# Products of constants without a reader, put in front of TensorE's longer waits in a four-layer decoder kernel

**Profile.** The page is one execution under the profiler, slowest core; times in us unless marked ns, Lnnn a source line. Parts: engine busy times, 40 slices in busy tenths (PEclk is TensorE's granted clock), DMA queues, the critical chain, the costliest instruction groups (busy, mean ns, idle before and its releaser), DMA issues.

```text
span 2480.4 us, 29019 instructions
## 1 busy us (share of the span) xinstructions
PE 2269.9 (92%) x11286; PEld 1047.4 (42%) x11286; DVE 1273.3 (51%) x2489; ACT 1221.3 (49%) x2102; POOL 238.2 (10%) x323
## 2 busy tenths in 40 slices
PE   6989999999899999899999899969996999879984
PEld 2334653444343444344444446533333444343332
DVE  5456655445545556777654584652115736552213
ACT  6534555666547666566665664531115664331112
POOL 0000000000000420000000000112221002111231
PEclk9999999999999999999999999979997999779997
DMA  5220002222232210222223131439973220328996
GB/s 191 85 96 9 1 34 79 108 101 78 81 108 85 103 68 35 93 98 98 81 94 115 73 99 52 188 140 376 401 285 142 102 102 1 154 101 317 393 413 235
DMA packets 68105, 335.86 MB, mean 135 GB/s; under 512 B 12104, under 2 KB 12392, under 8 KB 53760
## 3 DMA queue, kind: packets, MB, share of 16 engines
q1 hardware_dynamic: 50800, 266.11, 28.2%
q0 software_dynamic: 17168, 67.90, 7.2%
HBM read 370.64 MB, written 23.07 MB: 159 GB/s over the span
## 4 chain that ended last, share of the span: by engine, by line
PE 78%; DVE 10%; ACT 6%; issue 3%; DMA 2%; POOL 0%; DVEq 0%; SPq 0%; POOLq 0%; ACTq 0%
PE PB L375 11%; PE PB L376 11%; PE PB L377 11%; PE PB L3166 9%; PE PB L3190 4%; PE PB L1642 3%; PE PB L1643 3%; PE PB L1644 3%; PE PB L394 2%; PE PB L395 2%; PE PB L396 2%; DVE WS L313 2%; ACT junk L254 1%; PE PB L3153 1%; DMA T<-moe_x,small 1%
## 5 line engine op out<-in xcount | busy, mean ns | idle before, releaser
L375 PE MATMUL PB<-AS,WS 128*128 128x512 f16 x1416 | 544.5, 385 | 41.0 <-DVE AS L445 16.4
L376 PE MATMUL PB<-AS,WS 128*128 128x512 f16 x1416 | 544.0, 384 | 0.0
L377 PE MATMUL PB<-AS,WS 128*128 128x512 f16 x1416 | 543.4, 384 | 0.0
L313 DVE SCALAR_TENSOR_TENSOR WS<-raw,sc,WS 128x1024 f16<-128x1024 f32 (+3 forms) x288 | 324.7, 1188 | 92.4 <-ACT WS L300 92.4
L300 ACT ACTIVATE WS<-raw,sc 128x1024 f16<-128x1024 f32 (+3 forms) x288 | 284.3, 1056 | 63.9 <-DVE sc L280 63.9
L254 ACT ACTIVATE junk<-raw 128x1024 f16<-128x1024 f32 (+3 forms) x288 | 280.5, 974 | 9.0 <-ACT junk L423 0.4
L3166 PE MATMUL PB<-T 128*64 128x512 f32 x768 | 234.6, 614 | 14.9 <-issue 12.2
L375 PEld LDWEIGHTS PB<-AS,WS 128*128 128x128 f16 x1416 | 139.5, 99 | 232.9 <-issue 26.7
L377 PEld LDWEIGHTS PB<-AS,WS 128*128 128x128 f16 x1416 | 140.1, 99 | 172.1 <-issue 8.8
L376 PEld LDWEIGHTS PB<-AS,WS 128*128 128x128 f16 x1416 | 139.6, 99 | 165.9 <-issue 8.0
L3251 ACT ACTIVATE T<-PB 128x256 f32<-128x256 f32 x32 | 12.3, 383 | 290.8 <-PE PB L3166 290.8
(11 more groups left out here) (612 smaller groups left out, 3440.8 us busy)
## 6 DMA issues: line engine op xcount, KB each, us to landing
T<-in_moe_up SPq DMA_DIRECT2D x26, 2048.0 KB
raw<-in_w_up SPq DMA_DIRECT2D x22, 2048.0 KB, 7.8
T<-in_moe_down SPq DMA_DIRECT2D x26, 1024.0 KB
raw<-in_w_down SPq DMA_DIRECT2D x16, 1408.0 KB, 5.9
raw<-in_w_in_even SPq DMA_DIRECT2D x8, 2048.0 KB, 7.9
raw<-in_w_in_odd SPq DMA_DIRECT2D x8, 2048.0 KB, 7.8
moe_y<-X SPq DMA_DIRECT2D x32, 512.0 KB
WS<-in_moe_up SPq DMA_DIRECT2D x6, 2048.0 KB
```

Of the source, the lines that this page charges most:

```text
L313: e.scalar_tensor_tensor(lo[q], raw[q], s, hi[q], MUL, SUB).then_inc(*k.s("dve_split").up("lo", i, q))
L375: e.matmul(bank, wh[:, q, c, :], act.hi[c], start=c == 0, stop=False)
L376: e.matmul(bank, wh[:, q, c, :], act.lo[c], start=False, stop=False)
L377: m = e.matmul(bank, wl[:, q, c, :], act.hi[c], start=False, stop=c == kt - 1)
```

**Timings so far.**

| what | value |
|---|---|
| time, median of 3 runs | 2481.73 us (2478.76 to 2481.98) |
| the profiled execution's own time | 2482.16 us |
| its span | 2480.4 us |
| TensorE (PE) busy | 2269.9 us, 92% of the span |
| VectorE (DVE) busy | 1273.3 us, 51% |
| ScalarE (ACT) busy | 1221.3 us, 49% |
| chain that ended last, by engine | PE 78%, DVE 10%, ACT 6%, issue 3%, DMA 2% |
| granted clock of TensorE, mean of the execution | 0.955 of full speed |
| DMA | 335.86 MB, mean 135 GB/s |

**Reference program.**

```python
def first_block(x, ...):
    for layer in range(2):
        h = _rmsnorm(x, mix_norm[layer])
        x = x + mixer(h @ w_in) @ w_out          # MLA + retention, then GLA
        x = x + _conv_ffn(x, ffn_norm[layer], w_up[layer], conv_w, conv_b, w_down[layer])
    return x

def second_block(x, ...):
    h = x
    for layer in range(2):
        mix = fox_s5_mixer(h, ...) if layer == 0 else mlstm_mixer(h, ...)   # ends with @ w_out
        h = layer_norm(DN_ALPHA * h + mix, ln_g[layer, 0], ln_b[layer, 0])
        h = layer_norm(DN_ALPHA * h + hier_moe(h, ...), ln_g[layer, 1], ln_b[layer, 1])
    return h

def reference(x, ...):
    return second_block(first_block(x, ...), ...)
```

**Patch.** A new function issues float32 products of the constant tile of ones (128x128 by 128x128) into a PSUM bank whose next real product starts anew; nothing reads what it leaves there. It is called at these places: 30 products after the first norm's sums; 15 and 17 before the first tile of the output projections of the first and the last mixer; 13 after the sums of squares at the end of the three projections that are followed by an RMS norm; 10 before the first tile of each feed-forward's way down and 6 before its late part; 20 before the second block; in each experts' stage 8 and 18 before the first gathered rows are used, 16 after the first sum at its end, and 5 between its four groups of transposes. Three waits are new too: TensorE waits for the seventh output tile of the second feed-forward, for ScalarE's last copy of rows, and for the first sum at the experts' end, ahead of the products there.

```diff
+def pe_warm(k, e, out, n):
+
+    for _ in range(n):
+        e.matmul(out, k.cst("ones"), k.cst("ones"), start=True, stop=True, skip_group_check=True)
...
-def pe_out(k, e, w, stage, name, act, then, free, tile=pe_tile):
+def pe_out(k, e, w, stage, name, act, then, free, tile=pe_tile, warm=0):
...
             free(OUT_BANKS[t])
+        if t == 0:
+            pe_warm(k, e, k.PB[OUT_BANKS[0]][:, 0:128], warm)
         tile(k, e, w, name, t, act, k.PB[OUT_BANKS[t % 4]][:, :], t == 0)
...
+    if then == "rms":
+        pe_warm(k, e, k.PB[OUT_BANKS[0]][:, 0:128], 13)
...
         e.matmul(PB[7][:, :], k.cst("ones"), m.sq8[2 * i], start=i == 0, stop=i == 3).then_inc(*p.up("sum", "norm", i))
+    pe_warm(k, e, PB[0][:, 0:128], 30)
...
-    pe_out(k, e, w, "even0", "w_out_even", k.given_parts("even0", "mix"), "rms", free)
+    pe_out(k, e, w, "even0", "w_out_even", k.given_parts("even0", "mix"), "rms", free, warm=15)
...
-    pe_out(k, e, w, m.stage, m.down, m.parts, m.then, free, pe_down)
+    pe_out(k, e, w, m.stage, m.down, m.parts, m.then, free, pe_down, 10)
...
         if c == EARLY and t >= 2:
             w.wait_ge(*act.sig.past("out", t - 2))
+        if c == EARLY and first:
+            pe_warm(k, e, late[:, 0:128], 6)
...
     act = k.given_parts("even1", "x")
+    w.wait_ge(*k.s("dve_ffn1").past("out", 6))
+    pe_warm(k, e, PB[LATE_BANKS[0]][:, 0:128], 20)
...
     ids(0, 0, 1)
+    w.wait_ge(*a.past("row", 3, 1))
+    pe_warm(k, e, PB[0][:, 0:128], 8)
     ids(0, 1, 4)
+    pe_warm(k, e, PB[0][:, 0:128], 18)
     turn(0)
...
     down(NB - 1)
+    w.wait_ge(*v.past("sum", 0))
+    pe_warm(k, e, PB[0][:, 384:512], 16)
     for q in range(4):
+        if q:
+            pe_warm(k, e, PB[0][:, 384:512], 5)
         w.wait_ge(*v.past("z", q))
...
-    pe_out(k, e, w, "odd1", "w_out_odd_2", k.given_parts("odd1", "mix"), "mean", free)
+    pe_out(k, e, w, "odd1", "w_out_odd_2", k.given_parts("odd1", "mix"), "mean", free, warm=17)
```

**Estimate beforehand.** The prediction took TensorE to bound the kernel, its clock low behind each longer wait. Gains of 2.5 + 2 + 1 + 2 + 1.6 + 2 = 11.1 us gave 2471 us, 8 times in 10 between 2463 and 2479 us.

**Outcome.** New time over old: 0.9956, so close to no change.

The change took 2469.6 us (median; 2467.05 to 2471.27) against 2481.54 us before: a ratio of 0.9956 with a 95% interval of 0.9941 to 0.997, 7 to 15 us faster. The forecast was 2471 us.

A forecast was written before the change was run, and what follows sets the result against it.

The forecast's parts named there:

- the start of the second experts' stage: Second experts' stage: products at its start give nothing, since later waits such as 4.66 us, read as weights arriving, take it back.
- The products in the ways down: Both feed-forwards' ways down: filling the waits gives 2 us, less the products in TensorE's own path.
- the clock to be low behind each longer wait: Whole kernel: behind each longer wait TensorE's clock is at the lower level; the first output projection loses 2.9 us so.
- The clock of 0.58: In the way down: 0.58 over 4 us means 3.4 us at the lower level, 1.7 us lost.
- The experts' ends and the mLSTM start: Transposes at both experts' ends give 0.8 us each; the mLSTM start gives 1 us.
- The places behind the RMS norms: First tiles behind the RMS norms give nothing: even at full clock TensorE waits for VectorE's parts, 0.50 us before 394.61.
- The output projections and the start of the second block: First mixer's output projection gives 2.5 of 2.9 us, the mLSTM's 1 us, the start of the second block 1 us.
- The first experts' stage: Its first block takes 9.25 us against 7.02 us later; with its transposes the start gives 2 us.
- the sum of 11.1 us: Whole kernel: the gains 2.5 + 2 + 1 + 2 + 1.6 + 2 summed, for a forecast of 2471 us.

**Why the time was forecast well and several of its terms were not.**

The main cause of the measured gain of 11.9 us (2481.54 to 2469.6 us) is TensorE's clock. Before, TensorE stood still for some microseconds ahead of many stages, its granted clock fell to 0.50 (1.2 GHz of 1.2 and 2.4), and the first products of the stage ran at half speed: in the first mixer's output projection they started 0.43 us apart, and 0.22 us apart with the change. With the same number of products over 8 rows instead of 128 TensorE was just as busy ahead of this projection, its clock fell from 1.00 to 0.50 there all the same, and the kernel took 2509 us, a ratio of 1.0115. The Trainium skill, page TensorE: Matmul & The Clock Gate, section "What's actually happening", says that "the default state is throttled, and activity releases the throttle"; the traces agree for products over 128 rows (at the first experts' end the granted clock went from 0.50 at 1868 to 1872 us to 1.00 at 1876 to 1880 us while they ran), while products over 8 rows, 4.61 us of them without a break, did not even keep it up.

The gains by place below are read from single traces: how much earlier than before VectorE's instructions start, and how much of that lead came in a stretch.

**The largest single place is the start of the second experts' stage.** The prediction gave it nothing, as the later waits for weights would take the gain back. This is the main step that failed. With the products there alone the kernel took 2475.78 against 2479.75 us, ratio 0.998 (0.9969 to 0.9991), some 4 us; in the change's trace the stage gained 6.1 of 12.2 us, 2.7 of them in the first up block alone (9.83 to 7.09 us). The ratio is the surer size, as two kernels without products there gained 1.2 and 2.6 us in this stage too. The weights' arrival is no fixed moment: from the third block on, each load of up weights is issued when TensorE has finished the up block two before. With the products at this start alone the first block ended 4.66 us earlier, 1.1 of them gained ahead of the stage, and the first such load went out 4.65 us earlier. The later waits ahead of the up products of this stage were still there, but they moved forward with the loads and did not grow: 11.0 us before, 8.8 us with this start alone, 9.0 us with the change.

**The products in the ways down are a loss, not a gain.** The prediction put 2 us there. In the first way down the trace shows 0.1 us, in the second -1.6 us. The forecast took the clock to be low behind each longer wait, but behind the wait of 3.15 us ahead of the first way down it had stayed at 1.00 (622 to 630 us); behind a wait as long ahead of the second it did fall (0.78 at 1248 to 1252 us). The ten products start only when this wait has ended, since what releases them is the same line of VectorE that released the real products before; so they take 3.34 and 4.11 us in TensorE's own path. A later wait for parts of the weights took up 3.54 us of that in the first way down and 1.85 us in the second, as it was gone with the change. The clock of 0.58 from which the forecast took its gain stood behind this later wait in the first way down; there 1.1 us came back. In the second the clock had been at 1.00 behind it (1264 to 1272 us), and nothing came back. A kernel with products only at these and the other VectorE-paced places lost 2.7 us in the second way down.

**The experts' ends and the mLSTM start gave almost nothing** where the prediction had 0.8 + 0.8 + 1 us. The transposes did become twice as fast (1.97 to 1.04 us for eight), but behind them TensorE waits some 0.5 us before groups of products for VectorE's parts: -0.1 us for the first end and the mLSTM start together. At the last end VectorE's lead grew by 0.2 us (12.95 to 13.17 us), and by 0.2 us in both other kernels with products over 128 rows there. That the span ended only 12.2 us earlier lies in the stores behind it, where neither of these two kernels lost anything.

**The places behind the RMS norms gave nothing, as predicted.** At full clock the groups of three products still start 1.45 us apart, VectorE's pace.

**The output projections and the start of the second block were sized about right in the change's trace**: 2.2 us for 2.5 predicted, 1.5 for 1, and 1.8 for 1. The two projections are not sure to the last microsecond: kernels without products there gained 1.6 us in the first and 1.0 us in the last, and one with them 0.1 us in the last, by where the clock happened to fall.

**The first experts' stage gained 0.6 us where the prediction put 2 us on its start.** Three kernels without products at this start gained 0.5 to 1.5 us in the stage too, so none of it is sure to be theirs. The products ended 2.46 us before the gathered rows came, and the clock fell again in that wait (0.50 at 1652 to 1656 us). In a kernel with products only at both output projections, the second block's start and the experts' starts the wait was 2.11 us and the first up block was slow too, 8.79 us. In one with products at the experts' starts alone the wait was 1.84 us, the clock held, the block took 7.09 us and the stage gained 4.5 us.

**3.2 us came in the attention of the second block, where nothing was put.** Before, the clock fell there in two stretches (granted clock 0.65 at 1500 to 1504 us, 0.52 to 0.63 at 1512 to 1520), after only in one. The three programs that are alike up to that point (before, the two with products only at experts' starts) all show it as before; the five that have products earlier all gained 3.2 to 4.9 us. Why the falls moved is left open; the prediction could not have had it.

So it is in part luck that the sum of 11.1 us came near the measured 11.9. By the places in the change's trace, a missing 6 us in the second experts' stage and 3 us in the attention stood against about 8 us promised to the ways down, the ends, the mLSTM start and the first experts' start. Whether the places add up is not shown: the experts' starts alone took 0.9963 of the time of before, all but these starts 0.9974, and the whole change 0.9956, and the intervals of about 0.001 each way leave room for both.

**What to carry to other kernels.**

Look first whether the clock is low behind a wait at all: behind a wait of 3.15 us ahead of the first way down it was at 1.00, behind one of 3.16 us ahead of the second at 0.78. Filling a wait to keep TensorE's clock up pays where TensorE itself paces the products behind it; where another engine hands over the operands one by one, fast products only wait longer. The filling must lie inside the wait: if the semaphore ahead of it is released together with the data, it is added to the path. Before calling a later wait for a load the taker of a gain, see what issues that load: if it is the engine that gained, the gain goes through to the end.

**What the runs showed of the hardware.**

- The clock depends on how many rows the products use, not only on TensorE being busy: products over 8 rows held TensorE busy from 334.74 to 339.29 us, and the products behind them still started 0.43 us apart, at a granted clock of 0.50 (337 to 343 us), where it was 1.00 behind products over 128 rows. In the kernel before, sixteen records over 8 rows ran 14 us at a clock of 0.50.
- Where the clock falls in a stretch of short waits can change with the program ahead of it: the attention of the second block took 3.2 to 4.9 us less in the traces of all five kernels that had products earlier, and the same time in the three that had none; how it comes about is open. The Trainium skill, page TensorE: Matmul & The Clock Gate, section "What's actually happening", says that the number of slow products at the start varies with the phase at which the kernel meets the gate. The traces agree in kind: with the same 26 products ahead of the first experts' stage its first up block took 8.99 us in one kernel and 7.09 us in another.
